# Residual tiles issued four mix units ahead, early key loads moved into the gate stage

**Profiler page.** One profiled execution on the slowest core, in us unless ns is written; L12 is line 12 of the kernel. 1 busy time (PEld: TensorE's weight loads), 2 busy tenths in 40 slices (PEclk: granted clock), 3 DMA queues, 4 the chain that ended last, 5 costly groups with the idle time before them and its releaser, 6 DMA issues.

```text
span 2268.3 us, 37202 instructions; the slowest of 8 cores (2252.9 to 2268.3 us)
## 1 busy us (share of the span) xinstructions
PE 2171.4 (96%) x15758; PEld 1419.4 (63%) x15758; DVE 952.1 (42%) x1065; ACT 329.6 (15%) x488; POOL 148.8 (7%) x284
## 2 busy tenths in 40 slices
PE   4999999999999998999999899999999999999994
PEld 2656666666666665656665566776677667766783
DVE  1272433232222221125336423862277237723676
ACT  2530110100111012211112411001100110011110
POOL 0000000000000010022221000000000000000000
PEclk8999999999999999999999999999999999999997
DMA  8645455545444497389999243443444434434444
GB/s 207 143 86 96 80 101 92 99 78 96 77 84 89 77 211 155 60 139 167 171 155 159 34 75 59 81 82 59 75 75 75 75 60 75 80 66 75 75 75 167
DMA packets 51281, 226.18 MB, mean 100 GB/s; under 512 B 6192, under 2 KB 8624, under 8 KB 32304
## 3 DMA queue, kind: packets, MB, share of 16 engines
q0 software_dynamic: 40320, 189.06, 48.1%
q1 hardware_dynamic: 10800, 34.75, 4.7%
HBM read 400.63 MB, written 12.20 MB: 182 GB/s over the span
## 4 chain that ended last, share of the span: by engine, by line
PE 91%; DMA 5%; DVE 2%; issue 1%; ACT 1%; DVEq 0%; POOL 0%; SPq 0%; ACTq 0%; POOLq 0%
PE PS L610 61%; PE PS L957 19%; DMA Z<-xT 2%; PE PS L642 2%; DMA wbuf<-w_mix 2%; PE PS L725 1%; PE PS L713 1%; PE PS L763 1%; PE PS L874 1%; DVE BIG L1554 1%; DMA UW<-cv 1%; PE PS L786 1%; PE PS L848 0%; PE PS L800 0%; PE PS L838 0%
## 5 line engine op out<-in xcount | busy, mean ns | idle before, releaser
L610 PE MATMUL PS<-BIG,wbuf 128*128 128x384 bf16 (+1 forms) x3840 | 635.2, 327 | 1.2 <-ACT UW L1085 1.2
L610 PE MATMUL PS<-Z,wbuf 128*128 128x384 bf16 x3648 | 600.0, 327 | 0.0
L610 PEld LDWEIGHTS PS<-BIG,wbuf 128*128 128x128 bf16 x3840 | 375.7, 98 | 253.6 <-issue 3.0
L610 PEld LDWEIGHTS PS<-Z,wbuf 128*128 128x128 bf16 x3648 | 356.1, 98 | 234.7 <-issue 3.2
L957 PE MATMUL PS<-M,wbuf 128*128 128x288 bf16 x2048 | 261.5, 286 | 0.1
L610 PE MATMUL PS<-M,wbuf 128*128 128x384 bf16 x1344 | 230.0, 327 | 11.6 <-DMA wbuf<-w_mix 7.5
L957 PEld LDWEIGHTS PS<-M,wbuf 128*128 128x128 bf16 x2048 | 200.3, 98 | 51.1 <-issue 0.4
L1468 DVE SCALAR_TENSOR_TENSOR UW<-PS,rbc 128x1152 f32<-128x1152 f32 x64 | 86.9, 1357 | 325.9 <-PE PS L610 315.9
L957 PE MATMUL PS<-UW,wbuf 128*128 128x288 bf16 x1536 | 199.7, 286 | 0.0
L610 PEld LDWEIGHTS PS<-M,wbuf 128*128 128x128 bf16 x1344 | 127.8, 98 | 93.7 <-issue 15.0
L1134 ACT ACTIVATE M<-UW 128x1152 bf16<-128x1152 f32 x64 | 74.4, 1163 | 748.8 <-DVE UW L1468 748.8
(11 more groups left out here) (192 smaller groups left out, 1304.7 us busy)
## 6 DMA issues: line engine op xcount, KB each, us to landing
wbuf<-w_up POOLq DMA_DIRECT2D x32, 1024.0 KB, 8.1
wbuf<-w_down POOLq DMA_DIRECT2D x32, 1024.0 KB, 8.1
Z<-xT SPq DMA_DIRECT2D x16, 577.0 KB, 9.4
BIG<-xT SPq DMA_DIRECT2D x16, 576.0 KB, 39.4
y<-BIG SPq DMA_DIRECT2D x16, 576.0 KB, 5.9
wbuf<-w_cx POOLq DMA_DIRECT2D x8, 1024.0 KB, 9.1
wbuf<-w_v POOLq DMA_DIRECT2D x8, 1024.0 KB, 11.6
wbuf<-w_bu POOLq DMA_DIRECT2D x8, 1024.0 KB, 10.2
```

The source lines that it names most:

```text
L610: m = e.matmul(a[:, t, 0:w], lhsT=wb[:, k0 + k, col:col + P], rhs=src[:, k0 + k, t * NW:t * NW + w], start=(k == 0), stop=(k == nk - 1))
```

**Starting point.**

| what | before |
|---|---|
| time, median of 3 | 2271.61 us (2270.12 to 2319.52) |
| profiled execution: its time, its span | 2270.08 us, 2268.3 us (core 1, the slowest) |
| spans of cores 0, 2, 3, 4, 5, 6, 7 | 2261.7, 2259.7, 2264.4, 2252.9, 2266.2, 2261.6, 2265.8 us |
| TensorE, VectorE, ScalarE busy | 96%, 42%, 15% of the span |
| TensorE's wait for a slab of w_mix, cores 0 to 7 | 3.8, 7.5, 3.6, 5.6, 2.3, 5.6, 4.6, 6.4 us |
| residual tiles BIG<-xT, issue to landing | median 39.4 us; shortest to longest of all xT loads 5.3 to 58.3 us |
| mix weights, issue to landing | 7.9, 21.9, 39.1 us (shortest, median, longest) |

**Computes.**

```python
u, v, bg, cg, xin, ga, gb = jnp.split(rmsnorm(x, g) @ w_in, IN_SPLITS, axis=-1)
...
merged = jax.nn.sigmoid(ga) * (y_a @ w_branch_a) + jax.nn.sigmoid(gb) * (y_b @ w_branch_b)
h = x + merged @ w_mix_out                                   # the mix stage adds the residual x
h = h + cross_attn(rmsnorm(h, norm_x_g), k_mem, v_mem, w_q, w_x_out)   # cached keys and values
h = h + jnp.square(jax.nn.relu(rmsnorm(h, norm_mlp_g) @ w_up)) @ w_down
```

**Change tried.** The residual tiles, which were issued in two bursts of eight, are issued one at a time: tiles 0 to 3 after the last gate unit as before, tile k from 4 on when mix unit k - 4 is done. The first four key loads, which were issued after the last gate unit, are issued after BB units 7, 9, 11 and 13, one each. The key loads into the other seven buffers still wait for mix unit 0.

```diff
             e.wait_ge(pe_unit, PE["GB", 15])
-            for k in range(8):
-                e.dma_start(out=R[:, k, :], in_=xT[k, :, 0:TO]).then_inc(xr_in[k], 16)
-            e.wait_ge(pe_unit, PE["BB", 15])
-            for k in range(8, KC):
+            for k in range(KC):
+                if k >= 4:
+                    e.wait_ge(pe_unit, PE["mix", k - 4])
                 e.dma_start(out=R[:, k, :], in_=xT[k, :, 0:TO]).then_inc(xr_in[k], 16)
...
             for i, u in enumerate(kv_units):
-                need = PE[kv_units[i - NKV]] if i >= NKV else PE["GB", 15] if i < 4 else PE["mix", 0]
+                need = PE[kv_units[i - NKV]] if i >= NKV else PE["BB", 2 * i + 7] if i < 4 else PE["mix", 0]
                 loads.append((need, PE[u], u[0], i))
```

**Effect.** Change in run time: -0.41%.

The changed kernel takes 2261.21 us (median of 5, 2260.53 to 2263.43) against 2271.32 us for the kernel before in the same comparison. The ratio is 0.9959, with a 95% interval of 0.9947 to 0.9970: faster by about 9 us, 6.8 to 12.0 us by the interval. In some executions part of the chip is disturbed and slower, which the ratios leave out and the medians of single times do not, so the experiments are told by their ratios, and the one disturbed profile, of the kernel with the seven later key loads held back, by its undisturbed cores 0 to 3.

What follows compares the result with a forecast made beforehand. The prediction took TensorE to bound the kernel where the change acts, except for one hole ended by a late slab of mix weights. Its sum was 2271.6 - 9 = 2262.6 us; it predicted 2262.5 us, between 2257 and 2269 us.

Steps and rivals of the forecast that it cites:

- The hole goes, 8.9 us on the slowest core: Mix stage: TensorE's one hole, 7.5 us, and the 1.4 us of the slow unit after it go, 8.9 us in all.
- The slab lands in 15 to 25 us: Mix stage: the late slab of mix weights lands in 15 to 25 us instead of 39.09, inside the 31 us allowed.
- Four mix units are enough for a residual tile: Mix stage: a residual tile gets four units, about 32 us, plus one unit of slack from the second accumulator.
- The way to slower: Mix stage: residual tiles still need 58 us, 20 over their slack, in three rounds: 2323 us; over 2% slower: 0.02.
- The gate stage takes the four key loads for nothing: Gate stage: four key loads go back into it, where the DMA share is only 0.49.
- Cores 1, 5 and 7 come to the same span of about 2259 us: Whole span: taking away each core's own wait brings all three to about 2259 us; the slowest gains some 9 us.

**Why the prediction was right.**

**The main cause: one late slab of weights stopped TensorE once on each core, and the change lets it land in time.** In the kernel before, the fourth slab of mix weights took 39.1 us from issue to landing on the slowest core, and TensorE wanted it after 31.4 us. The hole of 7.5 us and the slow unit after it (9.39 instead of 7.96 us) are 8.9 us. In the changed kernel the same slab takes 20.1 us and there is no hole. From the start of mix unit 0 to that of mix unit 15, the slowest core took 129.20 us before (811.87 to 941.07) and 120.15 us after (811.62 to 931.77): 9.05 us less. The ratio of 0.9959 (0.9947 to 0.9970) is 9.3 us of 2271.3; the medians differ by 10.1 us.

**The hole is causal, not a mark of something else.** With the whole change in place and that slab alone issued late by hand, a hole of 9.5 to 13.5 us came back on every core, and the time went to 1.0031 (1.0019 to 1.0043) of the kernel before. On the slowest core hole and slow unit were then 14.6 us, 5.7 us more than in the kernel before, which by itself would give 1.0025: inside the interval, so no other cost of the bursts of residual tiles is needed.

**Point by point.**

- *The hole goes, 8.9 us on the slowest core*: right; 9.05 us in the mix stage.
- *The slab lands in 15 to 25 us*: right; 17.8 to 20.1 us over the eight cores. The prediction called it an estimate and gave no working for it.
- *Four mix units are enough for a residual tile*: right. The tiles from 800 us on land in 4.2 to 11.2 us on the slowest core, against 32 us. The way to slower, tiles that still need the 58 us of the burst, didn't come about: issued one at a time, the same tiles land in a fifth of that at most. (Its sum had a slip: 58 us less the slack of 32 + 8 = 40 us is 18 us, not 20.)
- *The gate stage takes the four key loads for nothing*: right. In 640 to 700 us, with one of the four loads, the DMA share went from 0.49 to 0.53, and TensorE stayed busy for 60.00 of 60.00 us. All four come before the mix stage, and the eight cores start that at 807.1 us on average, against 807.2 us before.
- *Cores 1, 5 and 7 come to the same span of about 2259 us*: wrong. They came to 2248.9, 2249.3 and 2255.9 us, and core 6 was the slowest at 2261.6. The step took each core's start as fixed. Core 1 started the mix stage at 811.87 us in the execution before and at 802.23 in the one after; which core starts last differs from execution to execution. The sum held because the last core, whichever it is, started it near 812 us in both. That the two agree to 0.25 us is luck: in single executions of three other kernels of this case the last core started it at 808.89, 812.57 and 814.31 us. The gain of 9 us doesn't rest on that, since the ratio is taken over several executions; that the forecast of 2262.5 us came within 1.3 us of the time is in part this luck.

**What the prediction did not see: the change does more than the hole asked for.** It named both halves as the cure. Each alone is enough: with only the residual tiles spread the ratio was 0.9960 (0.9945 to 0.9975), and with only the four key loads moved 0.9967 (0.9954 to 0.9979). Even with neither, a kernel that only held back the seven other key loads until mix unit 8 came to 0.9956 (0.9941 to 0.9972). The intervals overlap, so these times don't rank the four kernels. The landing of the slab does, though the ranges of the two halves overlap too:

| kernel | slab from issue to landing, over the cores | median | wait for a mix slab |
|---|---|---|---|
| before | 33.9 to 39.1 us | 36.7 us | 2.3 to 7.5 us on all eight cores |
| early keys moved, residual in bursts | 30.6 to 32.4 us | 31.2 us | none on six cores, 0.3 and 0.7 us on two |
| residual spread, early keys as before | 26.5 to 31.6 us | 28.0 us | none |
| both (the change) | 17.8 to 20.1 us | 18.5 us | none |
| neither, seven later keys held back (cores 0 to 3) | 14.1 to 14.5 us | 14.3 us | none |

On the slowest core before, TensorE wanted the slab 31.4 us after its issue. The kernels with one half show how sharp that edge is: landings of up to 31.2 us cost nothing, and those of 31.6, 31.8, 31.9 and 32.4 us lengthened the mix stage of their core by 0.1, 0.3, 0.5 and 0.9 us. So everything that lands sooner gives the same time, and what lies below the edge is margin; either half alone leaves some core without any. The two halves don't simply add up: by the medians the early keys alone bring the slab 5.5 us sooner, the residual alone 8.7 us, and both together 18.2 us.

**Why key loads weigh so much.** These are the DMA queues of the kernel before, core 1, from 790 to 870 us (packets, MB, share of the 16 engines); q0 is GpSimd's, q1 SyncE's.

```profile
q0 software_dynamic: 2254, 7.85, 60.3%
q1 hardware_dynamic: 2148, 8.38, 33.7%
```

GpSimd's queue, whose loads turn float32 into bf16, wrote 7.85 MB in 60.3% of the DMA engines' 80 us, which is 6.1 us for each MB; SyncE's, nearly all residual tiles, wrote 8.38 MB in 33.7%, 3.2 us for each MB. Seven key loads of 0.26 MB are 11 us of the engines' time, and in the same queue ahead of the slab. From 800 us on both queues moved in every 10 us, GpSimd's with 48% to 78% of the engines, so the slab's queue never had them to itself. The Trainium skill, "DMA: Bandwidth & Descriptors", section "Issuing engines are not separate DMA queues", says that transfers issued by different engines run on the same 16 DMA engines and interleave; the two shares, 60.3% and 33.7% of one window, agree. That the seven loads weigh so much because they share the slab's queue is argued from these shares: no run put the same bytes into another queue.

**What to carry to other kernels.**

When an engine that is busy 96% of the time has a single hole that ends in a transfer, compare that transfer's time to landing with the time from its issue to the moment it is wanted: the difference, with the slow stretch after the hole, was the whole gain here, and each of four ways to bring the transfer that much sooner earned it. Look first at what stands in the same queue directly ahead, and move what is not wanted for a long time; holding back seven loads that were wanted only after 950 us brought the slab from 36.7 to 14.3 us (medians over the cores), spreading twelve residual tiles of another queue to 28.0 us. Once every core has some margin, stop: moving more bought no time here.

**What the runs showed that was not expected.**

- A core that starts the mix stage later tends to have a longer hole. Before, the core that started at 802.02 us waited 2.3 us, the one at 811.87 us 7.5 us, and the six between (804.07 to 809.37) 3.6 to 6.4 us. So the change took most from the core that set the time: against the 120.15 us that the stage takes on every core of the changed kernel, it was 2.4 to 9.05 us longer, and on the slowest core by the most. This is one execution, and it was not so in the kernel with only the early keys moved, where the core that started at 806.10 us waited 0.7 us and the last, at 814.31 us, not at all. The cause stays open.
- The unit after a hole is not always slower. After waits of 3.6 to 13.5 us it took 9.4 to 10.9 us instead of 7.96; after those of 2.26 us in the kernel before, and of 0.31 and 0.73 us with the keys moved alone, it took 7.96 us, at no loss.
- The slab with the seven key loads out of its way landed after 14.3 us, where counting their 11 us of DMA time at the queue's share had given 21 us. Why it came that much sooner stays open.
